# The expert loop of a mixture-of-experts stage written out, with another order of the routing and of the first expert

### What does this kernel compute?

```python
def moe_ffn(x, w_router, b_router, w_gu, b_gu, w_down, b_down):   # 32 experts, top 4, widths 1024
    logits = (xt @ w_router + b_router).astype(jnp.float32)
    top_logit, top_e = lax.top_k(logits, TOP_K)
    gate = jax.nn.softmax(top_logit, axis=-1)
    ...
    def expert_block(args):
        xb, e = args
        h = xb @ w_gu[e] + b_gu[e]
        h_gate, h_up = jnp.split(h, 2, axis=-1)
        h_gate = jnp.minimum(h_gate, SWIGLU_LIMIT)
        h_up = jnp.clip(h_up, -SWIGLU_LIMIT, SWIGLU_LIMIT)
        act = h_gate * jax.nn.sigmoid(SWIGLU_ALPHA * h_gate) * (h_up + 1.0)
        return act @ w_down[e] + b_down[e]
    ...
# around it: h = layer_norm(ALPHA * h + attention), then h = layer_norm(ALPHA * h + moe_ffn(h))
```

### What was edited?

The first round of experts is written out on all four engines: 31 steps and 31 turns of loads one after the other, with constant semaphore values; the loops stay only for further rounds. Chunks 2 and 3 of the stage are cut elsewhere: the high parts before the layer norm, the low part of chunk 2 during the last projection, that of chunk 3 after the first two gathers. `picked` is signalled before the selection matrix of the biases is built (that has a semaphore of its own now), three of the four `residual` products move behind the counts, two of the first four gathers move between the products of the first expert, and the first expert's up products go to banks of their own, so that they don't wait for its gate rows to be read. The buffer slots of the cut chunks are turned by one. In each step some cuts and copies of ScalarE and VectorE change places.

```diff
...
         bias_parts = sb("bias_parts", [96, 2 * D], BF16)
-        bc = sb("bc", [P, 512])
+        bt = sb("bt", [P, 1024])
...
         chunk_mask = sb("chunk_mask", [P, REL_W], BF16)
         flip_bf = sb("flip_bf", [P, P], BF16)
-        turn_by = sb("turn_by", [P, 2, TB, 2, HD])
...
 
         h_rows, m_g = x[:, 0, :], x[:, 1, 0:512]
-        m_u, m_sig = bc[:], turn_by[:].rearrange("p t b w d -> p (t b w d)")
+        m_sig = x[:, 1, 512:1024]
+        m_wide = bt[:].rearrange("p (k s) -> p k s", k=KT)
+        m_u = m_wide[:, :, 0:SLOTS]
+        by_slot = lambda t: t.rearrange("p (k s) -> p k s", k=KT)
         ln1 = raw[:, 1, :].rearrange("p (a d) -> p a d", a=2)
         down_bias = raw[0:N_E, 0, 0:D]
...
 
-            s = c % (CUT if c < MOE_C0 else MOE_CUT)
+            s = c % CUT if c < MOE_C0 else (c - MOE_C0 - 1) % MOE_CUT
             return (w_hi[:, s, :], w_lo[:, s, :]) if s < CUT else (w_hi3[:], w_lo3[:])
 
...
 
-        round_laps = lambda r: (ROUND_C // LAP) * r
-        step_c = lambda e: MOE_C0 + 8 + EXPERT_C * e
+        round_laps = lambda r: None if isinstance(r, int) else (ROUND_C // LAP) * r
+        step_t = lambda s: 8 + EXPERT_C * s
+        pairs = lambda s: (2 - 2 * (s % 2), 2 * (s % 2))
+
+        def cut_no(t, laps):
+
+            return MOE_C0 + t + (0 if laps is None else LAP * laps)
+
+        def moe_slot(t, laps):
+
+            return cut_slot(MOE_C0 + t)
+
+        def moe_raw(t, laps):
+
+            return t % RAW, 16 * (MOE_C0 // RAW + t // RAW + 1) + (0 if laps is None else 16 * laps)
+
+        def used_no(t, laps):
+
+            return MOE_C0 + t + 1 if laps is None else MOE_C0 + t + 1 + LAP * laps
 
...
-            def expert_chunk(part, e, j, c, laps):
...
                 rows = "e (p k) n -> p (e k) n" if part == "down" else "e (k p) n -> p (e k) n"
                 src = w[bass.ds(e, 1), 256 * j:256 * (j + 1), col:col + D].rearrange(rows, p=P)
-                load_chunk(c, src, laps, shape=2)
-
-            def expert_loads(r):
+                sp.wait_ge(lo_made, cut_no(t, laps) - RAW + 1)
+                k = t % RAW
+                sp.dma_start(raw[:, k, :].rearrange("p (a n) -> p a n", a=2), src).then_inc(raw_loaded[k], 16)
+
+            def first_loads():
+
+                for j in range(4):
+                    expert_chunk("gate", 0, j, j)
+                for j in range(4):
+                    expert_chunk("up", 0, j, 4 + j)
+                for e in range(N_E - 1):
+                    for j in range(4):
+                        expert_chunk("gate", e + 1, j, step_t(e) + j)
+                    for j in range(4):
+                        expert_chunk("down", e, j, step_t(e) + 4 + j)
+                    for j in range(4):
+                        expert_chunk("up", e + 1, j, step_t(e) + 8 + j)
+                for j in range(4):
+                    expert_chunk("down", N_E - 1, j, ROUND_C - 4 + j)
+
+            def more_loads(r):
 
                 laps = round_laps(r)
...
-                    expert_chunk("gate", 0, j, MOE_C0 + j, laps)
+                    expert_chunk("gate", 0, j, j, laps)
                 for j in range(4):
-                    expert_chunk("up", 0, j, MOE_C0 + 4 + j, laps)
+                    expert_chunk("up", 0, j, 4 + j, laps)
                 with sp.Fori(0, N_E - 1) as e:
                     at = laps + 2 * e
...
-                    expert_chunk("down", N_E - 1, j, step_c(N_E - 1) + j, laps)
-
-            expert_loads(0)
-            sp.wait_ge(lo_made, MOE_C0 + ROUND_C - 5)
+                    expert_chunk("down", N_E - 1, j, ROUND_C - 4 + j, laps)
+
+            first_loads()
+            sp.wait_ge(lo_made, cut_no(ROUND_C - 6, None) + 1)
             sp.dma_start(down_bias, a["moe_b_down_2"][0]).then_inc(down_bias_loaded, 16)
             sp.wait_ge(crowd_made, 1)
...
 
-                    sc.wait_ge(chunk_used, c + 1 + LAP * laps - (CUT if c < MOE_C0 + MOE_AHEAD else MOE_CUT))
+                    sc.wait_ge(chunk_used, c + 1 + LAP * laps - (CUT if c < MOE_C0 else MOE_CUT))
                 sc.activation(cut_slot(c)[0], raw[:, c % RAW, :], ACT.Copy).then_inc(hi_made, 1)
+
+            def moe_cut(t, laps=None):
+
+                k, n = moe_raw(t, laps)
+                sc.wait_ge(raw_loaded[k], n)
+                sc.wait_ge(chunk_used, used_no(t - MOE_CUT, laps))
+                sc.activation(moe_slot(t, laps)[0], raw[:, k, :], ACT.Copy).then_inc(hi_made, 1)
 
             def warm(func):
...
             attend(u_moba, attention_groups("moba"))
             turn(t_moba_o)
             project(g_moba_out, c_moba_out, range(2), None)
+            moe_cut(2)
             sc.wait_ge(moe_loaded, MOE_LOADS)
             sc.activation(wr2[:, :, 0, :], wr[:], ACT.Copy).then_inc(wr_cut, 1)
-            cut(MOE_C0 + 2)
+            moe_cut(3)
             layer_norm(0)
...
             warm(ACT.Exp)
-            cut(MOE_C0 + 3)
...
             def first_step(r):
-                laps, c, first = round_laps(r), MOE_C0, isinstance(r, int)
-                if not first:
-                    for j in range(4):
-                        cut(c + j, laps)
-                for j in range(4):
-                    gathered_rows(N_E * r + j, (j + 1) % 4, 0, j)
+                laps = round_laps(r)
+                if laps is not None:
+                    for t in range(4):
+                        moe_cut(t, laps)
                 for j in range(3):
-                    cut(c + 4 + j, laps)
-                read_rows(None if first else 2 * N_E * r, 0, c + 3, laps)
-                cut(c + 7, laps)
+                    gathered_rows(N_E * r + j, 2 + j % 2, 0, j)
+                moe_cut(4, laps)
+                gathered_rows(N_E * r + 3, 3, 0, 3)
+                moe_cut(5, laps)
+                moe_cut(6, laps)
+                read_rows(None if laps is None else 2 * N_E * r, 0, 3, laps)
+                moe_cut(7, laps)
                 gate_rows(N_E * r, 0)
                 gathered_rows(N_E * r + 4, 1, 1, 0)
-                for j in range(3):
-                    cut(c + 8 + j, laps)
+                for t in range(8, 11):
+                    moe_cut(t, laps)
 
             def step(base, s, laps):
 
-                e, c = base + s, step_c(s)
-                p, q = 2 * (s % 2), 2 - 2 * (s % 2)
-                read_rows(2 * e + 1, p, c - 1, laps)
-                cut(c + 3, laps)
-                cut(c + 4, laps)
+                e, t = base + s, step_t(s)
+                p, q = pairs(s)
+                read_rows(2 * e + 1, p, t - 1, laps)
+                moe_cut(t + 3, laps)
+                moe_cut(t + 4, laps)
+                moe_cut(t + 5, laps)
                 turned_picks(e, s % 2, p + 1)
-                cut(c + 5, laps)
                 activations(e)
-                cut(c + 6, laps)
-                read_rows(2 * e + 2, q, c + 3, laps)
-                cut(c + 7, laps)
-                cut(c + 8, laps)
+                moe_cut(t + 6, laps)
+                moe_cut(t + 7, laps)
+                read_rows(2 * e + 2, q, t + 3, laps)
+                moe_cut(t + 8, laps)
                 gate_rows(e + 1, q)
-                cut(c + 9, laps)
                 if s < PIECES:
                     gathered_rows(e + 5, q + 1, (s + 5) // 4, (s + 5) % 4)
-                cut(c + 10, laps)
-                outputs(e, s % 2, p, c + 7, laps)
-                for j in range(4):
-                    cut(c + 11 + j, laps)
+                moe_cut(t + 9, laps)
+                moe_cut(t + 10, laps)
+                outputs(e, s % 2, p, t + 7, laps)
+                moe_cut(t + 11, laps)
+                for j in range(3):
+                    moe_cut(t + 12 + j, laps)
...
+            def first_round():
+                first_step(0)
+                for s in range(N_E - 1):
+                    step(0, s, None)
+                last_step(0)
...
+            def moe_cut(t, laps=None):
+
+                ve.wait_ge(hi_made, cut_no(t, laps) + 1)
+                hi, lo = moe_slot(t, laps)
+                ve.tensor_tensor(lo, raw[:, moe_raw(t, laps)[0], :], hi.bitcast(F32),
                                  ALU.subtract).then_inc(lo_made, 1)
...
                     cut(c + 1 + AHEAD)
+                    if c + 2 == MOE_C0:
+                        moe_cut(2)
                     if add is None:
                         continue
...
                 ve.tensor_tensor(xn_lo[:, b, :], x[:, b, :], xn_hi[:, b, :].bitcast(F32), ALU.subtract).then_inc(xn_lo_made, 1)
-            cut(MOE_C0 + 2)
 
             r = [0]
...
             ve.wait_ge(chosen_made, 1)
-            cut(MOE_C0 + 3)
-
             ve.wait_ge(crowd_done, 1)
...
                 slots = iota_row[:, 0:SLOTS].unsqueeze(1).to_broadcast([P, 4, SLOTS])
                 for b in range(TB):
-                    ve.tensor_tensor(pick[:, par, b, :].rearrange("p (e s) -> p e s", e=4), slots,
```

(235 more changed lines are left out.)

36 lines of the change are left out of this document (20 added, 16 removed).

### What does the profiler show before the change?

One profiled execution on the slowest core, in us unless ns is written; L12 is line 12 of the kernel. 1 busy time (PEld: TensorE's weight loads), 2 busy tenths in 40 slices (PEclk: granted clock), 3 DMA queues, 4 the chain that ended last, 5 costly groups with the idle time before them and its releaser, 6 DMA issues.

```text
span 2432.1 us, 32811 instructions
## 1 busy us (share of the span) xinstructions
PE 2229.5 (92%) x12741; PEld 1888.6 (78%) x12741; DVE 1713.7 (70%) x1377; ACT 1470.4 (60%) x1370; POOL 35.0 (1%) x26
## 2 busy tenths in 40 slices
PE   7999999999999879999988999999898999989997
PEld 7997778998997758997766777777776777777775
DVE  6556636555556855555457989889898889989996
ACT  5545445445545344333446878778777878877883
POOL 5000000000000000000000000000000000000000
PEclk9999999999999959999998999999999999999997
DMA  8654344554654404554346999999999999999994
GB/s 266 204 195 159 114 139 139 190 187 147 202 183 162 156 1 152 189 183 158 116 164 241 372 356 371 365 323 370 351 373 367 322 370 361 368 349 368 383 380 150
DMA packets 225273, 604.62 MB, mean 249 GB/s; under 512 B 12277, under 2 KB 105409, under 8 KB 208661
## 3 DMA queue, kind: packets, MB, share of 16 engines
q1 hardware_dynamic: 225140, 602.83, 70.0%
HBM read 601.70 MB, written 1.09 MB: 248 GB/s over the span
## 4 chain that ended last, share of the span: by engine, by line
PE 34%; DVE 12%; issue 10%; ACT 7%; DMA 2%; DVEq 0%; SPq 0%; ACTq 0%
PE ps L1703 7%; PE ps L1704 7%; DVE sb_w_lo L841 6%; ACT sb_w_hi L544 5%; PE ps L1381 4%; PE ps L1382 4%; PE ps L1383 4%; PE ps L1712 3%; DMA sb_raw<-in_moe_w_down 2%; DVE sb_m L1273 1%; DVE sb_bc L1265 1%; PE ps L1685 1%; DVE sb_bc L1262 1%; PE ps L1684 1%; DVE sb_xs L1256 1%
## 5 line engine op out<-in xcount | busy, mean ns | idle before, releaser
L841 DVE TENSOR_TENSOR sb_w_lo<-sb_raw,sb_w_hi 128x2048 fp32r<-128x2048 f32 x564 | 1278.8, 2295 | 475.2 <-ACT sb_w_hi L544 474.8
L544 ACT ACTIVATE sb_w_hi<-sb_raw 128x2048 fp32r<-128x2048 f32 x564 | 1069.7, 1914 | 411.8 <-PE ps L1383 292.5
L1703 PE MATMUL ps<-sb_w_hi,sb_xs 128*128 128x512 f32 x1024 | 420.8, 411 | 0.0
L1381 PE MATMUL ps<-sb_xT_hi,sb_w_hi 128*128 128x256 f32 x1408 | 397.8, 283 | 8.1 <-DVE sb_xT_lo L862 8.1
L1704 PE MATMUL ps<-sb_w_lo,sb_xs 128*128 128x512 f32 x1024 | 404.4, 395 | 0.0
L1383 PE MATMUL ps<-sb_xT_hi,sb_w_lo 128*128 128x256 f32 x1408 | 396.5, 282 | 0.0
L1382 PE MATMUL ps<-sb_xT_lo,sb_w_hi 128*128 128x256 f32 x1408 | 396.5, 282 | 0.0
L1381 PEld LDWEIGHTS ps<-sb_xT_hi,sb_w_hi 128*128 128x128 f32 x1408 | 266.4, 189 | 10.6 <-issue 4.5
L1703 PE MATMUL ps<-sb_w_hi,sb_m 128*128 128x512 f32 x512 | 214.9, 420 | 63.7 <-DVE sb_m L1273 63.7
L1382 PEld LDWEIGHTS ps<-sb_xT_lo,sb_w_hi 128*128 128x128 f32 x1408 | 266.6, 189 | 1.6
L1383 PEld LDWEIGHTS ps<-sb_xT_hi,sb_w_lo 128*128 128x128 f32 x1408 | 266.4, 189 | 0.0
(11 more groups left out here) (227 smaller groups left out, 2346.2 us busy)
## 6 DMA issues: line engine op xcount, KB each, us to landing
sb_raw<-in_moe_w_gate_up SPq DMA_DIRECT2D x256, 1024.0 KB, 7.8
sb_raw<-in_moe_w_down SPq DMA_DIRECT2D x128, 1024.0 KB, 7.3
sb_raw<-in_ffn_w_gate SPq DMA_DIRECT2D x44, 1024.0 KB, 5.4
sb_raw<-in_ffn_w_up SPq DMA_DIRECT2D x44, 1024.0 KB, 5.4
sb_raw<-in_ffn_w_down SPq DMA_DIRECT2D x44, 1024.0 KB, 4.8
sb_raw<-in_w_in SPq DMA_DIRECT2D x20, 1024.0 KB, 5.1
sb_raw<-in_a_w_in SPq DMA_DIRECT2D x12, 1024.0 KB, 5.1
sb_raw<-in_w_out SPq DMA_DIRECT2D x8, 1024.0 KB, 5.0
```

The costliest lines, as they stand in the source:

```text
L544: sc.activation(cut_slot(c)[0], raw[:, c % RAW, :], ACT.Copy).then_inc(hi_made, 1)
L841: ve.tensor_tensor(lo, raw[:, c % RAW, :], hi.bitcast(F32), ALU.subtract).then_inc(lo_made, 1)
L1381: pe.matmul(o, l_hi, r_hi, start=start, stop=False)
L1703: pe.matmul(ps[:, bank + h, :], l, hi[:, w], start=start and j == 0 and k == 0, stop=False)
```

### How fast was the old version?

| | us |
|---|---|
| median of 3 executions | 2428.85 (2428.8 to 2435.3) |
| the profiled execution: its own time | 2434.1 |
| its span in the profile | 2432.1 |
| PE busy | 2229.5 (92%) |
| DVE busy | 1713.7 (70%) |
| ACT busy | 1470.4 (60%) |

### What was expected?

The prediction took the expert stage to be bound by its loads, 384 chunks of 1 MB. It summed 9 us at the front and 16 us from the loop's turns to a gain of 25 us: 2404 us, range 2388 to 2421.

### What happened to the run time?

The kernel now needs 3.4% more time.

| | before | after |
|---|---|---|
| median, us | 2428.82 (2424.36 to 2435.3) | 2510.55 (2509.51 to 2515.9) |
| ratio to before, 95% interval | | 1.0339 [1.0311, 1.0366] |
| span of the profile, us | 2432.1 | 2509.2 |
| mean granted clock of TensorE | 0.965 | 0.939 |
| PE, DVE, ACT busy, us | 2229.5, 1713.7, 1470.4 | 2265.4, 1715.5, 1462.8 |

What follows compares the result with a forecast made beforehand.

Steps and rivals of the forecast that it cites:

- 9 us at the front: Ahead of the first expert: moved cuts and selection matrix, fewer gathers and earlier up products, less residual products, gain 9 us.
- 16 us from the jumps of the loop: In the expert loop: the load rate falls at each turn, so writing the loop out gains some 16 us.
- the order of work inside a step matters only where it makes a gap: In the expert steps: loads set the end, so order inside a step counts only through gaps; no separate term.
- The rival that was named: Longer straight code fetched while DMA engines are full loses 1 us in each of 31 steps, about 2451 us; slower: 0.06.
- as foreseen (4.6 us): Ahead of the first gather: two cuts and the selection matrix move off the chain, a gain of 4.6 us.
- the 2 us that were put: Between the counts and the first gather: three residual products now stand there, a loss of about 2 us.
- the 4 us put on the first expert's up products: In the first expert: up products no longer wait for its gate rows, a gain of about 4 us.
- about 6 us for each of three turns: In the expert loop: slow loads around each turn cost about 6 us, for three turns some 16 us.
- two of the three effects: The front, put at 9 us, and the loop's turns, put at 16 us, both as gains.
- the third, without a term: The order of work inside the expert steps, held to matter only where it makes a gap; given no time.

### Why was the prediction wrong?

The forecast was 2404 us (2388 to 2421), a gain of 25: 9 us at the front, where the routing leads into the first expert, 16 us from the jumps of the loop, and nothing for the order of work inside a step. Measured was 2510.55 us against 2428.82.

**The main cause.** In each of 31 steps VectorE made the low part of the activations behind three cuts of weight chunks where it had been behind two. That is 2.2 us later (a cut takes 2.2 to 2.3 us), TensorE's wait for it grew from 2.1 to 4.8 us a step, and after the wait 8 to 13 products took 0.43 us instead of 0.23 in every step, which had been so in 7 steps of 31. With that one instruction moved ahead of the third cut again and all else as changed, the kernel took 2423.25 us, 0.9963 of the time of before, where the change took 2510.55 us, 1.0339 of it; 86.2 of the 92.2 us that the new order adds to the steps went with this one place. With only the order in the steps exchanged in the old, looped kernel it took 2530.02 us against 2435.16.

**The step that failed: "the order of work inside a step matters only where it makes a gap".** The prediction read a DMA share of 1.00 in the written-out stretch as a proof that the loads set the end, and gave the exchange of cuts in the steps no term. But a load starts only when the low part of a chunk six places earlier is made, and that hangs on VectorE, which hangs on ScalarE, which waits for TensorE to free a slot. The same rows of the kernel before had VectorE and TensorE busy for 92% and 92.5% of the stretch; with the loads at 1.00 three of four resources stood close to their limit in one ring (ScalarE at 82%), and one more cut ahead of the low part was more than the ring could take. After the change the DMA share was 0.91 and the loads waited for the ring; with the low part moved one cut forward again it was 0.97. The trace before also showed the place: TensorE waited for just this low part in 30 of 30 steps, 61.8 us in all, so whatever stood ahead of it was on the path. The Trainium skill says, under "TensorE: Matmul & The Clock Gate", section "Architectural detail: the array is 16× 32×32, not 1× 128×128", that the queues of ScalarE and VectorE are strict FIFO. This case's trace agrees: the high part was there at 1808.4 us, and the low part began at 1812.91, when the three cuts ahead of it were done.

**The clock was left out.** For the steps the prediction counted idle time alone. A wait of 4.45 us in a step left TensorE at the lower of its levels (512 columns in 0.43 us, that is 1.2 GHz, against 0.23 us near 2.4 GHz) for eleven products. With 18 useless products in the wait the clock stayed up in 27 of 31 steps, and the kernel took 2455.49 us, 1.0101 of before, although the low part still stood behind the third cut. This won back 57.7 of the 92.2 us that the order added to the steps. The low clock does not cost this everywhere: with the low part one cut earlier, products were slow in 27 of 31 steps too, and the steps were only 5.9 us longer in sum than with the old order. That the loads, back at a share of 0.97, covered the slow products there is a reading that was not tested by itself.

**The rival that was named was the wrong one.** Code fetched while the DMA engines are full was to cost 1 us in each step. With the code written out, the new routing and the old order in the steps the kernel took 2419.38 us, 0.9932 of before: the straight code did no harm. Nor did the change fetch more code: the two instruction queues in the profile moved 1.79 MB before and 1.58 MB after.

**The front, put at 9 us, gave 6.6.** From the last addition ahead of the layer norm to the first low part of activations it took 66.9 us before, 60.4 with the new routing and the old step order, and 62.6 in the changed kernel. Two cuts and the selection matrix left the chain, as foreseen (4.6 us), but the 0/1 matrix for the gathers (`pick`) was ready only 2.5 us earlier: where VectorE had made a cut of 2.2 us it now waited 1.40 us for the counts. The three residual products stand in the chain with 4.1 us, but they hold the first gather only 1.9 us behind `pick`, close to the 2 us that were put. So the first gather came 1.3 us earlier. The first product on a weight chunk came 6.3 us earlier, since only two of the four gathers stand ahead of it. From there to the low part it took 35.6 us before and 35.3 with the new routing and the old step order, now with the other two gathers inside; the 4 us put on the first expert's up products don't show as such.

**The loop's turns, put at 16 us, gave 10.5.** The forecast took about 6 us for each of three turns. The steps that jump back took 41.9 and 41.3 us, and 35.2 and 36.7 when written out, so 6.7 and 4.7 us, near what was foreseen; but there are two such jumps and not three, since the third turn leaves the loop, at 36.5 us against 35.4, and two other steps became longer by 1.2 and 1.5 us. That the jump stops an engine is seen in ScalarE's 3.7 us and TensorE's 1.5 us of idle time at the first one, with nothing that released them:

```profile
1594.78 1.03 ACT L739 ACTIVATE sb_x<-ps 128x1024 f32<-128x1024 f32 x1 [3.68 <-issue]
```

The Trainium skill ("Runtime: NRT & Kernel Launch", section "Instruction fetch mechanics") says that a taken branch out of the fetched window forces a fetch before execution goes on. The trace shows the stop, but no run here tells a fetch from another cost of the jump.

So two of the three effects had the right sign and together gave 16 us of gain where the old order in the steps was kept, by spans 2432.1 to 2415.7; the third, without a term, took 92.

### What carries over to other kernels?

A DMA share of 0.97 does not say that the order of the work is free: look at how busy the engines are that hand the buffers back, and at which instruction the matmul engine already waits for in every step. When a diff changes the order in an in-order queue, list for each result that another engine waits for how much work stands ahead of it before and after, and price each place; a single cut of 2.2 us in the wrong place cost more here than the removal of all loops and a shorter routing gave. And where TensorE holds up the rest, count a wait of it with the slow products that follow, not only with its own length.

### What was not expected of the hardware?

- Waits that differ little left TensorE at different clocks. After 1.73 us of idle time in a step before, the products ran at 0.23 us from the second on. With the low part one cut earlier, seven or eight took 0.43 us after most waits of 2.25 us, and none after three of them. With the wait filled, none were slow after 0.55 us, and after 1.89 us seven were in four steps of six.
- The slow clock can be free: with the low part one cut earlier the mean granted clock was 0.955, lower than the 0.965 of before, and the kernel took 2423.25 us against 2435.16.
- Work that is of no use can pay: 18 products of bfloat16 in each of the 31 steps raised the mean granted clock from 0.939 to 0.975 and brought the kernel from 1.0339 to 1.0101 of the time of before.
- Leaving a loop cost little (36.5 us against 35.4 for that step), jumping back in it 4.7 and 6.7 us.
